# Splitting half of the gated heads and the first output weights inside the prompt attention, and writing out TensorE's even passes

### Which function is being tuned?

```python
def even_layer(x, pool_prefix, pos, norm_g, w_in, v_gain, w_s, b_s, w_pool, pool_scale, w_out):
    h = rmsnorm(x, norm_g)
    u, v, z_a, p, z_b = split_cols(h @ w_in, EVEN_SPLITS)     # 5 x 1024 columns
    v = rmsnorm(v.reshape(b, t, A_HEADS, A_HEAD_DIM), ...)
    a = gmlp_mix(u, v, w_s, b_s) * jax.nn.silu(z_a)
    m = pool_mix(p, pool_prefix, pos, w_pool, pool_scale) * jax.nn.silu(z_b)
    y = x + (jnp.concatenate([a, m], axis=-1) @ w_out)
...
def nsa_core(q, ..., gates):     # compressed, selected and window branch
    return gates[..., 0:1] * o_c + gates[..., 1:2] * o_s + gates[..., 2:3] * o_w

def odd_output(x, o, z, w_out):
    gated = o.reshape(b, t, C_WIDTH) * jax.nn.silu(z)          # 16 heads of 128
    return x + (gated @ w_out)                                 # 2048 x 2048
```

### What does the change do?

The change has two parts. In the even input, TensorE's loop over the four iterations becomes straight code; the other engines keep their loops. At the attention's end, heads 0 to 7 are split during group 2 of the attention (one at every third unit), and the first output weight tile, which lands in a buffer of its own over the scores of the sample stage (`w_raw_early`), is split in quarters during group 3. For that, buffers of the attention move to the upper halves of `act_hi` and `act_lo`. The first output pass takes blocks 0 to 7 of both halves of the columns first and then blocks 8 to 15. The loads of the second output tile and of the first residuals are issued ahead of the loop of loads.

```diff
--- before.py
+++ after.py
@@ -254,6 +254,7 @@
         XO, o = at("residual_odd", o, [P, 2, T])
         YT, o = at("y_t", o, [P, 2, T])
         YS, o = at("y_rows", o, [P, 2, 5, P])
+        ODD_END = o
         assert o <= SKT_OFF
 
         o = L1_OFF
@@ -276,11 +277,16 @@
         KTS, _ = at("k_t", RAW_OFF, [P, 2, KV, SEQ])
         QC, _ = at("q_cmp", SKT_OFF, [P, REP, SEQ])
 
-        o = H_OFF
+        EARLY = KT // 2
+        o = H_OFF + EARLY * T * 4
         VB, o = at("v_static", o, [P, 2, 2, TT, P])
         PR, o = at("probs", o, [P, 4, SEQ])
-        PT_, o = at("probs_t", o, [P, 2, TT, SEQ])
-        CS, o = at("cmp_s_t", o, [P, SEQ])
+        assert o <= H_OFF + KT * T * 4
+        PT_, o = at("probs_t", H_OFF + (KT + EARLY) * T * 4, [P, 2, TT, SEQ])
+        assert o <= WHL_OFF
+        WRX, _ = at("w_raw_early", L1_OFF, [P, KT, P])
+        CS, o = at("cmp_s_t", ODD_END, [P, SEQ])
+        assert o <= SKT_OFF
         o = WHL_OFF
         CPP, o = at("cmp_probs", o, [P, TT, REP, 32])
         CPX, o = at("cmp_probs_t", o, [P, SEQ])
@@ -292,8 +298,9 @@
         AMX, o = at("a_max", o, [P, 8])
         ASM, o = at("a_sum", o, [P, 8])
         AW, o = at("a_w", o, [P, 8])
-        SZH, o = at("sz_head", o, [P, 2, T])
-        assert o <= WHL_OFF + 32768
+        assert o <= WHL_OFF + 8192
+        SZH, o = at("sz_head", WHL_OFF + 16384, [P, 2, T])
+        assert o <= WHL_OFF + 24576
 
         MP = ctx.enter_context(nc.psum_tensor("main", [P, 2, 512], F32))
         Y = ctx.enter_context(nc.psum_tensor("acc", [P, 2, 512], F32))
@@ -597,6 +604,8 @@
             for dst, name in ((COK[:], "cmp_ok"), (CBI[:], "cmp_bias")):
                 nc.sync.dma_start(dst.rearrange("p j e n -> p (j e n)"), cst(name)).then_inc(sem("attn_consts"), 16)
             sp.wait_ge(sem("z_out"), 16 * HEADS + 16)
+            sp.wait_ge(sem("pv_done"), NS)
+            nc.sync.dma_start(WRX[:], w_oout[:, :, 0:P]).then_inc(w_landed[N_ODD_OUT % 2], 16)
             for i in range(KV):
                 for e in range(REP):
                     sp.wait_ge(sem("o_used"), 4 * i + e + 1)
@@ -609,16 +618,24 @@
 
             sp.wait_ge(sem("s4_done"), 32 * KV)
             sp.wait_ge(sem("x1_out"), 256)
-            with sp.Fori(0, 8) as i:
+            def load_res(n, slot, kt):
+
+                wait(sp, evac[1], n)
+                nc.sync.dma_start(XO[:, slot], x1_scr[bass.ds(kt, 1)].rearrange("a p t -> p (a t)")).then_inc(
+                    sem(f"res_landed{slot}"), 16)
+
+            n, half = tile_no(N_ODD_OUT, 2, 0, 1)
+            load_w(sp, n, half, w_oout[:, :, P:2 * P])
+            sp.wait_ge(w_split, N_ODD_OUT + 3)
+            load_res(n - 1, 1 - half[1], 0)
+            load_res(n, half[1], 1)
+            with sp.Fori(1, 8) as i:
                 for c in range(2):
                     n, half = tile_no(N_ODD_OUT, 2, i, c)
-                    slot = half[1]
                     col = nc.sync.snap((2 * i + c) * P, min_val=0, max_val=D - P)
                     kt = nc.sync.snap(2 * i + c, min_val=0, max_val=KT - 1)
                     load_w(sp, n, half, w_oout[:, :, bass.ds(col, P)])
-                    wait(sp, evac[1], n)
-                    nc.sync.dma_start(XO[:, slot], x1_scr[bass.ds(kt, 1)].rearrange("a p t -> p (a t)")).then_inc(
-                        sem(f"res_landed{slot}"), 16)
+                    load_res(n, half[1], kt)
 
             for b in range(2):
                 sp.wait_ge(sem(f"y_out{b}"), 32 * 8 + 32)
@@ -689,11 +706,15 @@
             for k in range(KT):
                 nc.scalar.copy(HH[:, k], A[:, k, :]).then_inc(sem("hi_done"), 1)
 
+        def split_act_one(dve, q, k):
+
+            dve.wait_ge(sem("hi_done"), KT * q + k + 1)
+            nc.vector.tensor_tensor(HL[:, k], A[:, k, :], HH[:, k].bitcast(F32),
+                                    ALU.subtract).then_inc(sem("lo_done"), 1)
+
         def split_act_dve(dve, q):
             for k in range(KT):
-                dve.wait_ge(sem("hi_done"), KT * q + k + 1)
-                nc.vector.tensor_tensor(HL[:, k], A[:, k, :], HH[:, k].bitcast(F32),
-                                        ALU.subtract).then_inc(sem("lo_done"), 1)
+                split_act_one(dve, q, k)
 
 
         @block.tensor
@@ -803,7 +824,7 @@
                                            PGT[:, kv, s4, :], start=(c == 0), stop=(c == 7))
                 ins.then_inc(sem("pages_used"), 1)
 
-            with pe.Fori(0, PG) as i:
+            for i in range(PG):
                 for c, (kind, e) in enumerate(EV):
                     n, half = tile_no(N_EVEN_IN, 10, i, c)
 
@@ -811,7 +832,7 @@
                         if c < 8 and step in (11, 27):
                             page_sums(i, c, step // KT)
 
-                    main(pe, n, half, between, 0 if c == 0 else None)
+                    main(pe, n, half, between, 0 if i == 0 and c == 0 else None)
                     if kind == "u":
                         turn_v(i, e)
                     if kind == "za":
@@ -1203,8 +1224,25 @@
                 finish(3)
 
 
-            pe.wait_ge(sem("o_used"), HEADS + 2)
             pe.wait_ge(sem("c4_probs_t"), KV)
+
+            def main_joined(n, half):
+
+                slot = half[1]
+                pe.wait_ge(w_split, n + 3)
+                for late in range(2):
+                    for b in range(2):
+                        pe.wait_ge(sem("o_used"), HEADS + 1 + b)
+                        pe.wait_ge(evac[b], n + 1)
+                        for k in range(EARLY * late, EARLY * (late + 1)):
+                            if b == 0:
+                                pe.wait_ge(sem("lo_done"), KT * 3 + k + 1)
+                            for q, (w_, x_) in enumerate(((WH, HH), (WH, HL), (WL, HH))):
+                                ins = nc.tensor.matmul(MP[:, b, 0:HALF], w_[:, slot, k, :],
+                                                       x_[:, k, b * HALF:(b + 1) * HALF],
+                                                       start=(k == 0 and q == 0), stop=(k == KT - 1 and q == 2))
+                            if k == KT - 1:
+                                ins.then_inc(mm_done, 1)
 
             def turn_y(k, slot, n):
 
@@ -1220,8 +1258,10 @@
             def out_pass(i, first):
                 for c in range(2):
                     n, half = tile_no(N_ODD_OUT, 2, i, c)
-                    main(pe, n, half, None, 3 if first and c == 0 else None)
-                    if not (first and c == 0):
+                    if first and c == 0:
+                        main_joined(n, half)
+                    else:
+                        main(pe, n, half)
                         pn, (_, ps_) = tile_no(N_ODD_OUT - 1, 2, i, c)
                         turn_y(2 * i + c - 1, ps_, pn)
 
@@ -1501,13 +1541,25 @@
                     if w == 7:
                         wait(act, sem("c4_shifted"), i + 1)
                         nc.scalar.activation(CX[:], CX[:], ACT.Exp).then_inc(sem("c4_exp"), 1)
-
-
-            act.wait_ge(sem("o_used"), HEADS + 2)
+                    if i == 2 and w % 3 == 2 and w // 3 in range(1, EARLY + 1):
+                        k = w // 3 - 1
+                        act.wait_ge(sem("o_used"), k + 3)
+                        nc.scalar.copy(HH[:, k], A[:, k, :]).then_inc(sem("hi_done"), 1)
+                    if i == 3 and w in (5, 9, 13, 17):
+                        ks = slice(w - 5, w - 1)
+                        if w == 5:
+                            act.wait_ge(w_landed[N_ODD_OUT % 2], 16 * (N_ODD_OUT // 2) + 16)
+                        ins = nc.scalar.copy(WH[:, N_ODD_OUT % 2, ks], WRX[:, ks])
+                        if w == 17:
+                            ins.then_inc(w_hi, 1)
+
+
+            act.wait_ge(sem("o_done"), HEADS + 1)
+            for k in range(EARLY, KT):
+                act.wait_ge(sem("o_used"), k + 3)
+                nc.scalar.copy(HH[:, k], A[:, k, :]).then_inc(sem("hi_done"), 1)
             for b in range(2):
                 act.sem_inc(sem(f"y_out{b}"), 32)
-            split_hi(act, N_ODD_OUT, (N_ODD_OUT // 2, N_ODD_OUT % 2))
-            split_act_act(act, 3)
             act.sem_inc(sem("y_read"), 1)
             act.sem_inc(sem("y_read"), 1)
             y_p = O["y_prompt"].rearrange("(j p) c -> p j c", p=P)
@@ -2000,11 +2052,21 @@
                         seq5.do(nc.vector.tensor_tensor(a[:, SEQ:T], OSA[:, 4 * i + e2, :], SZH[:, e2 % 2, SEQ:T], ALU.mult))
                         nc.vector.tensor_tensor(a[:, 0:SEQ], MP[:, e2 % 2, :], SZH[:, e2 % 2, 0:SEQ],
                                                 ALU.mult).then_inc(sem("o_used"), 1)
+                    if i == 2 and w % 3 == 0 and w // 3 in range(3, EARLY + 3):
+                        split_act_one(dve, 3, w // 3 - 3)
+                    if i == 3 and w in (19, 21, 23, 25):
+                        ks = slice(2 * (w - 19), 2 * (w - 19) + 4)
+                        dve.wait_ge(w_hi, N_ODD_OUT + 1)
```

(9 more changed lines are left out.)

### What does the profiler show before the change?

One profiled execution on the slowest core, in us unless ns is written; L12 is line 12 of the kernel. 1 busy time (PEld: TensorE's weight loads), 2 busy tenths in 40 slices (PEclk: granted clock), 3 DMA queues, 4 the chain that ended last, 5 costly groups with the idle time before them and its releaser, 6 DMA issues.

```text
span 2242.5 us, 47774 instructions
## 1 busy us (share of the span) xinstructions
PE 2131.4 (95%) x17752; PEld 1890.0 (84%) x17752; DVE 824.8 (37%) x1227; ACT 738.9 (33%) x1208; POOL 403.1 (18%) x570
## 2 busy tenths in 40 slices
PE   3799999999999997999999999999999989998999
PEld 3588888898889996999999999987777755557999
DVE  3524133242253335322232332433333356665221
ACT  3322112222132223222222333456545345554221
POOL 2010100101000000542343555011221210000000
PEclk7899999999999996999999999999999999999999
DMA  7575765657724453555543335688887621103442
GB/s 240 174 216 153 229 200 175 206 163 229 225 77 142 141 178 95 162 161 162 179 130 102 105 98 177 192 278 273 283 300 270 217 92 48 48 25 108 124 141 80
DMA packets 374985, 370.00 MB, mean 165 GB/s; under 512 B 17793, under 2 KB 289354, under 8 KB 374034
## 3 DMA queue, kind: packets, MB, share of 16 engines
q1 hardware_dynamic: 338562, 287.25, 42.3%
q0 software_dynamic: 20640, 63.51, 8.4%
q10 hardware_dynamic: 15616, 16.98, 2.2%
HBM read 335.67 MB, written 49.21 MB: 172 GB/s over the span
## 4 chain that ended last, share of the span: by engine, by line
PE 88%; DVE 5%; DMA 3%; issue 3%; SPq 1%; ACT 1%; POOLq 0%; POOL 0%; ACTq 0%; DVEq 0%
PE main L363 58%; PE main L912 7%; PE aux L1120 3%; PE acc L802 3%; PE aux L993 3%; PE main L1163 2%; PE aux L1006 2%; DMA v_ring<-cache_sel_kv 2%; PE acc L1188 2%; PE acc L1055 1%; PE aux L852 1%; PE acc L1037 1%; DVE act_lo L664 1%; DVE a_max L1971 1%; PE main L1172 1%
## 5 line engine op out<-in xcount | busy, mean ns | idle before, releaser
L363 PE MATMUL main<-act_hi,w_hi 128*128 128x260 f32 x3616 | 1047.0, 290 | 45.6 <-DVE act_lo L664 16.7
L363 PE MATMUL main<-act_lo,w_hi 128*128 128x260 f32 x3616 | 1027.4, 284 | 0.0
L363 PE MATMUL main<-act_hi,w_lo 128*128 128x260 f32 x3616 | 1026.9, 284 | 0.0
L363 PEld LDWEIGHTS main<-act_hi,w_hi 128*128 128x128 f32 x3616 | 686.6, 190 | 114.8 <-issue 78.4
L363 PEld LDWEIGHTS main<-act_lo,w_hi 128*128 128x128 f32 x3616 | 688.0, 190 | 0.1
L363 PEld LDWEIGHTS main<-act_hi,w_lo 128*128 128x128 f32 x3616 | 687.8, 190 | 0.0
L350 DVE TENSOR_TENSOR w_lo<-w_raw,w_hi 128x2048 fp32r<-128x2048 f32 x129 | 297.9, 2309 | 297.6 <-ACT w_hi L345 291.7
L345 ACT CAST w_hi<-w_raw 128x2048 fp32r<-128x2048 f32 x129 | 245.7, 1905 | 60.7 <-issue 24.8
L912 PE MATMUL main<-act_hi,w_hi 128*128 128x260 f32 x512 | 162.7, 318 | 0.0
L912 PE MATMUL main<-act_hi,w_lo 128*128 128x260 f32 x512 | 145.5, 284 | 0.0
L912 PE MATMUL main<-act_lo,w_hi 128*128 128x260 f32 x512 | 145.2, 284 | 0.0
(11 more groups left out here) (276 smaller groups left out, 2050.4 us busy)
## 6 DMA issues: line engine op xcount, KB each, us to landing
cmp_pages<-cache_cmp_kv SPq DMA_DIRECT2D x256, 256.0 KB, 3.7
w_raw<-w_in_odd SPq DMA_DIRECT2D x56, 1024.0 KB, 5.5
w_raw<-w_in_even SPq DMA_DIRECT2D x40, 1024.0 KB, 5.7
k_ring<-cache_sel_kv SPq DMA_DIRECT2D x128, 256.0 KB, 4.1
v_ring<-cache_sel_kv POOLq DMA_DIRECT2D x128, 256.0 KB, 5.0
w_raw<-w_out_even SPq DMA_DIRECT2D x16, 1024.0 KB, 6.8
w_raw<-w_out_odd SPq DMA_DIRECT2D x16, 1024.0 KB, 6.9
win_kv_sample_out<-state_win_kv SPq DMA_DIRECT2D x8, 2044.0 KB, 10.2
```

What stands on the lines that cost most here:

```text
L363: ins = nc.tensor.matmul(MP[:, b, 0:HALF], w_[:, slot, k, :], x_[:, k, b * HALF:(b + 1) * HALF], start=(k == 0 and q == 0), stop=(k == KT ...
```

### How long did it take before?

| | before |
|---|---|
| time, median of 3 | 2244.68 us (2240.42 to 2246.82) |
| profiled execution, its own time | 2244.09 us |
| its span in the profile | 2242.5 us |
| granted TensorE clock, mean | 0.976 |
| TensorE busy | 2131.4 us (95%) |
| VectorE busy | 824.8 us (37%) |
| ScalarE busy | 738.9 us (33%) |
| GpSimd busy | 403.1 us (18%) |
| TensorE's share of the chain that ended last | 88% |

### What was predicted before the run?

The prediction took TensorE, busy 95% of the span, to set the end where the change acts. It summed 2244.7 - 7.0 - 10.0 + 1.5 = 2228.2, say 2229 us, range 2221 to 2238, with 0.83 for faster.

### Faster or slower?

The edit saved 0.81% of the run time.

The changed kernel takes 2225.52 us (median of five runs, 2224.36 to 2230.68); the kernel before 2246.82 us (median of five, 2240.42 to 2249.16). The medians lie 21.3 us apart; the ratio, 0.9919 with a 95% interval of [0.9902, 0.9936], makes it some 18 us. The profiled execution's span went from 2242.5 to 2223.9 us, 18.6 us less.

What follows compares the result with a forecast made beforehand.

Steps and rivals of the forecast that it cites:

- The three stops without a releaser: Even input stage: three TensorE stops, put down to the loop's jumps back, vanish when passes are written out; 7.0 us go.
- The start of the output gains 10 us: Attention's end: with half the splits and the weights ready, TensorE's 96 products end near 2046.3 instead of 2056.3.
- The low clock that the prediction named there: Output start, kernel before: TensorE waits until 2041.08, then runs at a low granted clock before keeping step with the splits.
- The 24 pieces moved into the attention: Prompt attention: split pieces moved onto ScalarE and VectorE should cost little; 1.5 us allowed.
- Straight code might cost its fetch in every pass: Rival, even input: code fetched as it runs loses 0.5 us in each of 40 passes, 2249 us; slower given 0.05.
- The sum was -15.5 us: Whole kernel: 7.0 and 10.0 us gained less 1.5 us for the moved pieces, from 2244.7 to 2228.2 us.

### Why was the prediction right?

It forecast 2229 us, from 2221 to 2238; 2225.52 us were measured, 0.8% less than before. The main cause is that TensorE, which sets the end, lost two groups of stops: three at the jumps of its even loop, and the one between the attention and the output passes. Each was also measured with the other half of the change left out: the even passes alone written out took 2234.30 us (ratio 0.9958), the early splits alone 2235.34 us (0.9965), and the product of the two ratios is 0.992, that of the whole. Term by term:

- *The three stops without a releaser belong to the jumps back of the loop of ten passes and go: 7.0 us.* Right in the cause, small by 1.3 us. With one jump instead of three, one stop of 2.21 us was left, at the place of that jump. The stretch with the jumps shrank by 8.3 us (447.9 to 439.6): behind one stop the granted clock had been low as well (0.83 from 366 to 376 us, some 1.4 us), the restarts after the stops cost some 0.7 us, and 0.9 us came back as a wait for the cache's pages, which the prediction, looking at waits for weights alone, had at nothing. The stop is a wait for code: TensorE's next product came 1.9 to 2.1 us after an instruction packet had landed at all seven stops of three kernels, and over that stretch the packets fell from 34 with three jumps to 30 with one and 27 with none. It takes a long body. TensorE's loops of two to six passes jump back 17 times in the kernel before with at most 0.17 us of idle time, and in the one of six passes no packet came at the last two of its three jumps; the stops stand at the jumps of bodies of ten and twenty passes alone.
- *The start of the output gains 10 us.* Right: 9.9 us, from 37.3 to 27.4 us between the last transposition of probabilities and the first output transposition. TensorE had stood 6.15 us and then kept step with the splits; now it starts at once, and its first pass takes 11.6 us at a granted clock of 1.00. The low clock that the prediction named there (0.84 over the 21.4 us from the last attention product to the end of the first pass) had cost nothing: with the even passes alone written out it was 0.76, and that stretch took the same 21.4 us. The waits overlap, so each preparation is seen by taking it away alone: with the weights split late 7.0 us come back (4.3 of stop, 2.7 of low clock behind it), with all heads split late 3.5 us, and 5.4 us when the order of the blocks is undone too. Neither half of the preparation alone gives the 9.9 us, and the weights are the larger.
- *The 24 pieces moved into the attention (16 for the heads, 8 for the weights) cost 1.5 us.* They cost less: 0.7 us over an attention of 219.2 us, and it is the heads' pieces that cost. The attention took 218.8 and 218.9 us in the two kernels with the weights' pieces alone, 218.9 with none (the even passes alone written out), and 219.8 with the heads' pieces alone. TensorE's waits for VectorE's scaled probabilities grew from 4.5 to 5.6 us, the longest from 0.6 to 1.2. Of the 224 us in which the kernel before runs its prompt attention VectorE is busy for 151 and ScalarE for 125; the pieces fit into the rest.
- *Straight code might cost its fetch in every pass, 2249 us.* It did not: the passes written out alone were 9 us faster, and no stop by issue stood among them. The 0.5 us a pass in this rival came from no row.
- The sum was -15.5 us; the change measured by the spans is -18.6. The jumps' larger term (1.3) and the cheaper pieces (0.8) account for 2.1 of the difference; the rest is in the start and the sample stage, which the change doesn't touch and which scatter by more than that from run to run (204.9 to 208.2 us and 1152.5 to 1158.5 us over the eight kernels' profiles).

### What carries over to other kernels?

Where a matmul engine that sets the end stops with no releaser named, look whether a loop's jump stands there, count the stops against the jumps, and see whether the instruction queue moved a packet at each; writing out a few long iterations removes them, and only the engine that sets the end needs it. Loops with short bodies had nothing to gain from it here: 17 jumps of loops of two to six passes left TensorE idle for at most 0.17 us each. At the seam of two stages list all that the first product of the next one waits for, and move all of it under the end of the previous stage: each preparation left behind gives back a part of the gain (7.0 of 9.9 us for the weights, 3.5 for half of the heads), in a stop and in what follows it, the low clock or a pace set by the splits. Small pieces on engines that are not the bottleneck and have idle time between units cost next to nothing (24 pieces for 0.7 us here).

### What was not expected of the hardware?

A jump back in a loop of ten or twenty passes cost TensorE between 1.67 and 3.23 us in seven stops of three runs, and one in a loop of two to six passes at most 0.17 us (17 jumps of the kernel before). From the start of the instruction packet to the next product it was 2.8 to 3.2 us at every stop; the length of the stop depends on how much work TensorE still had in hand when the packet started.

Behind some of the stops the clock fell to its lower level, 1.2 GHz, for a while, behind others not: low after the second of the kernel before, of 2.37 us (the stretch of 366 to 376 us at 0.83), and after stops of 3.23 and 2.00 us (0.85 and 0.83); not after the first of the kernel before, of 2.82 us (1.00 from 222 to 232 us), nor after one of 1.67 us (1.00). So the length of a stop doesn't settle it. After 1.68 us of standing before the first output pass, too, the clock was 1.00 over that pass in one kernel and 0.89 in another, with the same products up to the eighth block. What decides it isn't settled by these runs.
